# Casting weight blocks from DRAM to DRAM ahead of their first use in a macaron decoder block

## The edit

The blocks from 33 on are no longer cast into the ring. GpSimd's queue casts each once from `wf` to `scr`, both in DRAM, and all their uses are loads from `scr`; the first use waits for the semaphore of that cast. A cast waits for the fourth before it. Blocks 33 to 46 are cast between the ring casts of the first FFN of pair 0, one for every two of them; 47 to 64 beside the FFN half under tile 0, 65 to 79 beside the one under tile 1, each released by the progress of TensorE. Casts into the ring are left for blocks 0 to 32 alone, each once.

```diff
+RINGCAST = 33
+NPRE = 4
...
+        pre_sem = [sem(f"pre{i}") for i in range(NPRE)]
...
-        stored_at = {k: 1 + k % 2 if 33 <= k < 43 else 0 for k in range(NSTREAM)}
-        store_n = {k: n for n, k in enumerate(blk_no) if use_no[n] == stored_at[k]}
-        cast_list = [n for n, k in enumerate(blk_no) if use_no[n] <= stored_at[k]]
+        store_n = {k: n for n, k in enumerate(blk_no) if use_no[n] == 0 and k < RINGCAST}
+        cast_list = [n for n, k in enumerate(blk_no) if use_no[n] == 0 and k < RINGCAST]
...
+            def precast(k):
+                j = k - RINGCAST
+                if j >= NPRE:
+                    e.wait_ge(pre_sem[j % NPRE], 16 * (j // NPRE))
+                e.dma_start(out=scr[k], in_=wf[k]).then_inc(pre_sem[j % NPRE], 16)
+
+            def precast_beside(i, k, n_gates, n_down):
+                p, ff, half = cover(i)
+                for j in range(n_gates):
+                    e.wait_ge(s_pa, 2 * unit(p, ff, F0[half] + j - j % 2, j % 2) + 2)
+                    precast(k + j)
+                for j in range(n_down):
+                    e.wait_ge(s_pb, down_no(p, ff, half, *divmod(2 * j + 1, NR)))
+                    precast(k + n_gates + j)
...
-            cast_upto(place[("a1", 0, F0[1])])
+            for j in range(3):
+                cast_upto(NS + 2 * j + 2)
+                precast(RINGCAST + j)
             e.dma_start(out=bands[:], in_=c_bands).then_inc(pw_sem, 16)
             e.dma_start(out=poolw_t[:], in_=pool_w.rearrange("g c e -> c g e")).then_inc(pw_sem, 16)
+            for j in range(3, 14):
+                cast_upto(NS + 2 * j + 2)
+                precast(RINGCAST + j)
             for i in range(NT):
-                cast_upto(place[("in", i, 0)] + NS)
                 for c in range(NTT):
                     rope_q(i, c)
-                    if c == 2:
-                        cast_upto(place[("in", i, 4)] + NS)
-                cast_upto(place[("in", i, 6)] + NS)
                 if i == 0:
                     e.wait_ge(s_rg, 1)
                 for c in range(NTT):
                     gate(i, c)
-            cast_upto(len(stream))
+                if i == 0:
+                    precast_beside(0, 47, 12, 6)
+                if i == 1:
+                    precast_beside(1, 65, 10, 5)
...
                 if not is_cast(n):
                     free_slot(e, n)
-                    m = store_n[blk_no[n]]
-                    e.wait_ge(wb_sem[m % NS], 16 * n_store[m])
+                    k_blk = blk_no[n]
+                    if k_blk < RINGCAST:
+                        m = store_n[k_blk]
+                        e.wait_ge(wb_sem[m % NS], 16 * n_store[m])
+                    elif use_no[n] == 0:
+                        j = k_blk - RINGCAST
+                        e.wait_ge(pre_sem[j % NPRE], 16 * (j // NPRE + 1))
                     e.dma_start(out=ring[s][:], in_=scr[blk_no[n]]).then_inc(ring_sem[s], 16)
```

## The computation

```python
h = x
h = h + 0.5 * swiglu(rmsnorm(h, ffn1_norm), ffn1_w1, ffn1_w3, ffn1_w2)

u = rmsnorm(h, mix_norm)
proj = u @ w_in                      # 1024 -> 512 + 4 * 512
u_pool, q, k, v, g = split(proj)
a = pool_mixer(u_pool, pool_w, pool_scale)
b = retention(q, k, v, g, ret_norm)
h = h + concatenate([a, b], axis=-1) @ w_out

h = h + 0.5 * swiglu(rmsnorm(h, ffn2_norm), ffn2_w1, ffn2_w3, ffn2_w2)
return rmsnorm(h, final_norm)
```

## The kernel as it stood

| quantity | value |
|---|---|
| median of 3 runs | 2357.05 us (2357.03 to 2358.9) |
| the profiled execution, its own time | 2357.61 us |
| span of its slowest core (core 0) | 2356.1 us |
| spans of cores 0 to 7 | 2356.1, 2334.6, 2337.0, 2352.9, 2338.9, 2350.5, 2339.2, 2345.8 us |
| PE (TensorE) busy | 2293.0 us, 97% |
| DVE, ACT, POOL busy | 36%, 32%, 10% |
| chain of waits that ended last | PE 89%, DMA 4%, DVE 3%, issue 2% |
| queue q0 (casts, GpSimd's) | 50.37 MB, 13.2% of the span of the 16 DMA engines |
| queue q1 (SyncE's loads and stores) | 256.42 MB, 34.3% |
| casts into the ring | 95, median 8.6 us from issue to landing |
| loads from `scr`, stores to `scr` | 281 with 3.9 us, 80 with 6.3 us |

### One profiled run, no edit

How to read it: one execution, slowest core, us unless ns; L and a number is a source line. 1 busy time by engine, 2 the same in 40 slices (tenths; PEclk the granted TensorE clock), 3 DMA queues, 4 the chain that set the end, 5 groups by cost and what they waited for, 6 DMA issues and landing times.

```text
span 2356.1 us, 33894 instructions; the slowest of 8 cores (2334.6 to 2356.1 us)
## 1 busy us (share of the span) xinstructions
PE 2293.0 (97%) x11259; PEld 1075.4 (46%) x11484; DVE 855.8 (36%) x1352; ACT 745.9 (32%) x1450; POOL 235.1 (10%) x296
## 2 busy tenths in 40 slices
PE   6999899999999999999999999999999999999998
PEld 3444344444444444445444444444444444444443
DVE  3223533333412272343432246234255234352224
ACT  3102362054210255215321124512634502632012
POOL 1100310220000030020000003003003003000000
PEclk9999999999999999999999999999999999999999
DMA  9976734543876876332442246433244233245122
GB/s 229 234 167 153 122 116 130 108 135 112 172 197 141 192 166 256 98 108 91 123 141 72 90 119 204 156 91 126 77 126 134 77 116 117 72 108 170 63 81 98
DMA packets 176614, 311.40 MB, mean 132 GB/s; under 512 B 102848, under 2 KB 107072, under 8 KB 176448
## 3 DMA queue, kind: packets, MB, share of 16 engines
q1 hardware_dynamic: 160656, 256.42, 34.3%
q0 software_dynamic: 14496, 50.37, 13.2%
q10 hardware_dynamic: 1296, 2.43, 0.4%
HBM read 277.75 MB, written 58.72 MB: 143 GB/s over the span
## 4 chain that ended last, share of the span: by engine, by line
PE 89%; DMA 4%; DVE 3%; issue 2%; POOL 1%; ACT 0%; SPq 0%; DVEq 0%; POOLq 0%; ACTq 0%
PE ps L330 51%; PE ps L345 23%; PE ps L356 8%; PE ps L547 5%; DMA h<-x 1%; DMA ring<-wf 1%; DMA xnT<-xnb 1%; DVE h L917 1%; DVE mix_t L970 1%; DMA xmT<-xnb 1%; DVE PT L967 0%; PE ps L452 0%; POOL qs L1180 0%; PE ps L433 0%; PE ps L470 0%
## 5 line engine op out<-in xcount | busy, mean ns | idle before, releaser
L330 PE MATMUL ps<-xnT,ring 128*128 128x512 bf16 x5508 | 1229.2, 380 | 7.6 <-DVE xnT L923 1.1
L330 PEld LDWEIGHTS ps<-xnT,ring 128*128 128x128 bf16 x5632 | 548.8, 98 | 650.1 <-issue 6.2
L345 PE MATMUL ps<-ring,actT 128*128 128x512 bf16 x2764 | 607.7, 379 | 2.7
L931 DVE TENSOR_TENSOR actT<-silu,ps 128x512 bf16<-128x512 f32 x352 | 241.6, 686 | 963.6 <-PE ps L330 803.3
L661 ACT ACTIVATE silu<-ps 128x512 f32<-128x512 f32 x352 | 210.3, 598 | 810.5 <-PE ps L330 809.5
L345 PEld LDWEIGHTS ps<-ring,actT 128*128 128x128 bf16 x2816 | 275.5, 98 | 332.3
L356 PE MATMUL ps<-ring,xmT 128*128 128x512 bf16 x1245 | 290.3, 385 | 19.0 <-DMA xmT<-xnb 7.7
L939 DVE SCALAR_TENSOR_TENSOR h<-ps,h 128x512 f32<-128x512 f32 x256 | 176.6, 691 | 331.8 <-PE ps L345 331.8
L356 PEld LDWEIGHTS ps<-ring,xmT 128*128 128x128 bf16 x1280 | 123.4, 99 | 162.9 <-issue 28.8
L598 ACT ACTIVATE xnb<-h 128x1024 bf16<-128x1024 f32 x80 | 84.0, 1050 | 128.3 <-DVE h L939 58.8
L1161 POOL DMA_DIRECT2D ring<-wf x95 | 50.8, 537 | 720.0 <-PE ps L330 349.2
(11 more groups left out here) (73 smaller groups left out, 1006.4 us busy)
## 6 DMA issues: line engine op xcount, KB each, us to landing
ring<-scr SPq DMA_DIRECT2D x281, 512.0 KB, 3.9
ring<-wf POOLq DMA_DIRECT2D x95, 512.0 KB, 8.6
scr<-ring SPq DMA_DIRECT2D x80, 512.0 KB, 6.3
h<-x SPq DMA_DIRECT2D x32, 512.0 KB, 9.1
y<-h SPq DMA_DIRECT2D x32, 512.0 KB, 7.0
mix_t<-x SPq DMA_DIRECT2D x16, 512.0 KB, 5.8
gain<-gains ACTq DMA_DIRECT2D x4, 512.0 KB, 10.6
rope<-c_rope SPq DMA_DIRECT2D x8, 256.0 KB, 4.0
```

What stands on the lines that cost most here:

```text
L330: r = e.matmul(out=psum[2 * (u % 2) + half][:], lhsT=w[:, half, kc, :], rhs=xnT[:, kc, sub * T:(sub + 1) * T], start=(kc == 0), stop=(kc = ...
L345: r = e.matmul(out=psum[4 + row % 4][:], lhsT=actT[:, f, row * 128:(row + 1) * 128], rhs=w[:, m % 4, :], start=(f == 0), stop=(f == nf - 1))
L931: e.tensor_tensor(out=actT[:, f % FH[0], sub * T:(sub + 1) * T], in0=silu_t[u % 2][:], in1=psum[2 * (u % 2) + 1][:], op=ALU.mult).then_inc ...
```

## Timing with the edit

The edit cost 1.2% of the run time.

The changed kernel takes 2387.45 us (median), the kernel before 2357.98 us beside it: 1.0119 times as long, with a 95% interval of 1.0099 to 1.0139. In some executions of either kernel several cores are granted a lower clock and the time is several per cent longer; the ratios, the medians of the experiments and the spans averaged over cores leave these out, and without the one among its four the changed kernel's median is 2386.6 us. The profiled execution took 2386.63 us, its slowest core (core 0) spanned 2385.1 us, and the cores lie between 2368.0 and 2385.1 us.

A forecast was written before the change was run, and what follows sets the result against it. The prediction took TensorE, busy for 97% of the span, to bound the kernel nearly everywhere. 2357 us less 12 us won at the first projections, with the added casts' backlog absorbed, gave 2345 us, range 2334 to 2366.

The forecast's parts named there:

- What is won at the projections: First projections, 260 to 280 us: casts moved out of tiles 0 and 1 end the 6.0 us cast waits; 12 us won.
- the term of 46 us of engine time: First FFN of pair 0, 35 to 210 us: 14 added casts at 3.3 us each take 46 us of DMA capacity.
- I expect the backlog to be absorbed: First FFN of pair 0: a backlog of some 15 us in the casts' queue is absorbed by the six-block ring.
- 30 us of room: 35 to 210 us: engine shares of 0.98, 0.79 and 0.73 leave 1 + 13 + 16 = 30 us.
- the allowance: Ring in the first FFN: six blocks deep, about 7 us each, so casts may land up to 34 us after issue.
- Nothing won or lost: The other 33 casts replace casts of the same blocks under loaded, not full stretches with TensorE busy: no gain or loss.
- The way to the other side: First 240 us: backlog exceeds the ring's depth, TensorE stalls, clock falls; near 2372 us; slower by over 0.2%: 0.22.

## Review

### Why the prediction was wrong

The prediction was 2345 us with a range of 2334 to 2366; the measured time is 2387.45 us. The main cause of the slower outcome is that 14 whole-block casts from DRAM to DRAM were added to the first FFN of pair 0, where the 16 DMA engines were already nearly full. The casts that TensorE was using there then landed after 22.3 us instead of 10.5 us, TensorE ran out of weights at the down projections, and the input projections began at 295 us instead of 262 us. With the 14 casts cut to an eighth of their bytes, and their number, order and waits kept, the kernel took 2348.8 us, 0.9979 of the time before instead of 1.0119: those bytes cost about 33 us.

**What is won at the projections: the right mechanism, about the right size.** It was said that the gap near 270 us ends with transposed rows that casts hold up, and that moving these casts away gives 12 us. On core 0 of the changed kernel 13.6 us came back between the start of the projections and the second FFN, and the wait for transposed rows fell from 7.7 to 0.6 us; with the projections' casts back in the ring and only the second FFN's moved, it was there again, with 9.5 us. With all 47 casts moved but cut to an eighth, the kernel took 2339.4 us beside 2356.4 us before: 17 us are to be had if the casts were nearly free. A part of this is the choice of the core that was read. Only cores 0 and 3 wait for transposed rows before, and averaged over all eight the spans fell by 8.6 us.

**What is added: the term of 46 us of engine time was somewhat small.** It took the average of the whole run, 3.3 us of all engines for a cast, 14 times. In the loaded stretch from 30 to 240 us the cast queue took 71.3% of 210 us for 20.72 MB, or 3.8 us for 512 KB landed, so 53 us for 14. All transfers took 85.7% of the engines there before the change, and 101.4% after it: there is no idle time left.

**"I expect the backlog to be absorbed": this step failed.** The prediction saw that 46 us of work don't fit into 30 us of room, and that a backlog of some 15 us would form. It took it to be harmless because the ring holds six blocks, a block lasts 7 us, and so a cast may land up to 34 us after its issue. The backlog itself was about what was said: from 60 to 150 us the transfers of the ring's tile took 25.8 us in the median, against 11.9 us before. What was wrong is the allowance. It holds where the gates take a block every 7 us, but the down projection takes its first three blocks within 2 us, so the first had 30.5 us from its issue, the second 28 us and the third 18.4 us. They took 35.0, 37.0 and 36.1 us, and TensorE waited three times, 15.7 us in all. Had all of them had 34 us, waits of 1 to 3 us would have been left, by an estimate from these times. In the second half the third block took only 23.7 us, well inside the 34 us, and TensorE still waited 5.3 us for it. The trace of before holds this: there the third block is issued at 98.2 us and wanted at 116.4 us.

With the same 14 blocks copied on SyncE's queue instead, as float32 and so with twice the bytes written, the ring's casts still took 20.7 us and the kernel 2404.4 us: having a queue to themselves didn't protect them. The Trainium skill (DMA: Bandwidth & Descriptors, section "SWDGE vs HWDGE vs iDMA", under "Issuing engines are not separate DMA queues") states that transfers begun by different engines run on the same 16 DMA engines and interleave. By that rule this run agrees.

**"Nothing won or lost" from the other 33 casts: this failed too, by less.** It was said that the casts for the second FFN only replace casts of the same blocks, beside work that keeps TensorE busy. But the last five, issued from 614 to 631 us, meet transposes of xnT that the second FFN needs, and loads from scratch behind them. SyncE's queue from 616 us on (start, us, transfers):

```profile
616.02 16.35 SPq L1276 DMA_TRANSPOSE xnT<-xnb  x4
632.52 5.44 SPq L1330 DMA_DIRECT2D ring<-scr  x2
638.06 4.46 SPq L1252 DMA_DIRECT2D mix_t<-x  x1
642.67 18.26 SPq L1284 DMA_TRANSPOSE xmT<-xnb  x4
```

The queue could issue the two loads only after the transposes, from 632.5 us on, and they landed 21.7 and 23.4 us later, when TensorE's wait of 9.1 us ends, at 656 us. Before, the queue needed 7.7 us to issue four such transposes; here it needed 9.3 us for the four at 596 us and then 16.4 and 18.3 us. Three cores have a wait of about 9 us there, the others 4.5 us or less. Cutting these 33 casts to an eighth too, after the 14, brought the kernel from 0.9979 to 0.9930 of the time before, so they cost about 12 us of the slowest core, and 5 us of the average one; as the only change they made the average core 10 us longer. That the five last ones, rather than all 33, make the stall wasn't tried alone.

**The way to the other side** was a backlog beyond the ring's depth because casts from DRAM to DRAM cost more than 3.3 us, a stall of some blocks and a falling clock, at 2372 us. This is near to what happened: the casts wanted at the first down projection took 35 to 37 us, just past the 34. It was given too small a chance, and missed the second stall and the size of the first: the waits of 21.0 and 7.4 us on core 0 grow to 32.6 us at the start of the projections, part of it through the clock, granted at 0.50 from 120 to 130 us.

The parts add up, as shares of the time before: all casts moved and nearly free 0.9930 (17 us less), with the later casts' bytes 0.9979 (12 us more), with the early ones' 1.0119 (33 us more). The intervals are 0.0020 wide to each side, so the two last steps are uncertain by about 7 us each. Averaged over the eight cores the steps are 8 us less, 5 us more and 36 us more.

What stays open is whether the 16 engines themselves are full, or the DRAM that all eight cores read: a share counts the time that packets took, and it can't tell the two apart. Open is also how much of the ring's late casts comes from standing behind the added casts in GpSimd's queue: the run with SyncE's copies shows that sharing the engines or the DRAM is enough to stall TensorE, not that this order is free.

### What to carry to other kernels

A transfer moved ahead of its use is only free where what carries it has idle time, and this is a sum over the stretch: the share before, plus the bytes added times the cost per byte in that stretch. Here, on core 0, 85.7% went with no wait for weights in the first FFN on any core, 87.8% (the early casts cut to an eighth) with single waits up to 5.4 us, and 101.4% with 18 to 28 us of them.

The depth of a ring is not an allowance by itself. What counts is the time from a block's issue to its first use, taken from the trace at the place where the reader takes several blocks at once; here it was 18 us and not 34. And a queue of its own is no protection; look at the landing times of all queues, which here rose together.

### What the runs showed of the hardware

A cast from DRAM to DRAM takes about as much of the engines as one into SBUF. Where the cast queue held only the former, from 530 to 590 us, it took 42.6% of the engines for 4.19 MB, or 3.2 us for 512 KB landed; where it held only the latter, from 700 to 790 us of the kernel before, it took 42.8% for 6.32 MB, again 3.2 us. From 30 to 240 us it was 3.4 us before, and 3.8 us with 13 of the former among 26 of the latter. The cast queue needed fewer packets, 7,072 for 42.51 MB over the run against 14,496 for 50.37 MB, and was no faster for that.

Transposes by DMA can grow threefold where casts beside them don't: from 600 to 660 us those of xnT took 9.3 us to land (eight of them), against 3.2 us in the kernel before (two), while casts took 10.0 us here and 10.2 us there. The engines' share stood at 1.36 from 640 to 650 us while they moved 46 GB/s.

Two cores of one run were granted 0.81 of the clock from 60 to 180 us with PE busy without a gap, 230 matmuls in 60 us where 279 are usual. A low clock isn't always the trace of a starved TensorE.
